# Decoder block, up projection: where halves are summed, what the convolution reads, and which engine makes the low parts

**Profiler page.** The page is one execution under the profiler, slowest core; times in us unless marked ns, Lnnn a source line. Parts: engine busy times, 40 slices in busy tenths (PEclk is TensorE's granted clock), DMA queues, the critical chain, the costliest instruction groups (busy, mean ns, idle before and its releaser), DMA issues.

```text
span 519.3 us, 10835 instructions; the slowest of 8 cores (508.9 to 519.3 us)
## 1 busy us (share of the span) xinstructions
PE 457.4 (88%) x3654; PEld 427.1 (82%) x3654; DVE 338.9 (65%) x533; ACT 262.7 (51%) x509; POOL 83.4 (16%) x80
## 2 busy tenths in 40 slices
PE   1999999989899999999999999994997877766982
PEld 0888688879899999998999999993987766655972
DVE  2357689675664564426887862224799999998642
ACT  3346898155544553466245331015777667765603
POOL 0001000000000000000000000010465666655400
PEclk9999999999999999999999999997899999996995
DMA  6981301493777666254202047992798878787401
GB/s 174 291 268 50 80 3 42 119 315 93 210 216 223 208 173 228 88 164 122 74 9 82 20 144 208 324 336 106 207 305 268 241 236 228 236 244 240 154 2 40
DMA packets 26005, 87.90 MB, mean 169 GB/s; under 512 B 2736, under 2 KB 4912, under 8 KB 25952
## 3 DMA queue, kind: packets, MB, share of 16 engines
q1 hardware_dynamic: 23856, 85.21, 54.0%
q10 hardware_dynamic: 2096, 2.00, 1.6%
HBM read 86.67 MB, written 0.52 MB: 168 GB/s over the span
## 4 chain that ended last, share of the span: by engine, by line
PE 66%; DVE 16%; issue 8%; DMA 5%; ACT 3%; POOL 1%; DVEq 1%; SPq 0%; ACTq 0%; POOLq 0%
PE psum_all L749 12%; PE psum_all L651 12%; PE psum_all L652 11%; PE psum_all L653 11%; PE psum_all L746 10%; DVE conv_v L1549 5%; PE psum_all L753 5%; DMA raw<-w_own 2%; DVE conv_g L1549 2%; DVE u_sum L1353 2%; DMA raw_r<-w_own 2%; DVE s_max L1446 1%; PE psum_all L922 1%; DMA raw<-xT 1%; DVE f_b L1557 1%
## 5 line engine op out<-in xcount | busy, mean ns | idle before, releaser
L1212 POOL TENSOR_TENSOR mix_lo_latent<-raw,mix_hi_latent 128x768 bf16<-128x768 f32 (+1 forms) x7 | 14.8, 2116 | 304.5 <-ACT mix_hi_latent L958 304.5
L651 PE MATMUL psum_all<-x_hi,ws_hi 128*128 128x512 f32 x112 | 44.7, 399 | 11.5 <-DVE ws_lo L1251 11.5
L746 PE MATMUL psum_all<-parts,mix_hi_own 128*128 128x260 f32 x240 | 36.9, 292 | 10.3 <-DVE mix_lo_own L1344 10.0
L1549 DVE SCALAR_TENSOR_TENSOR conv_v<-u_sum,par_sb,conv_v 128x128 f32<-128x128 f32 x44 | 44.2, 1004 | 2.6 <-DVE conv_v L1549 0.5
L652 PE MATMUL psum_all<-x_hi,ws_lo 128*128 128x512 f32 x112 | 44.2, 395 | 0.0
L653 PE MATMUL psum_all<-x_lo,ws_hi 128*128 128x512 f32 x112 | 44.1, 393 | 0.0
L746 PEld LDWEIGHTS psum_all<-parts,mix_hi_own 128*128 128x128 f32 x240 | 31.0, 188 | 12.6 <-issue 12.5
L651 PE MATMUL psum_all<-att_hi,ws_hi 128*128 128x260 f32 x128 | 36.8, 287 | 1.6 <-DVE q_rope L1421 1.6
L652 PE MATMUL psum_all<-att_hi,ws_lo 128*128 128x260 f32 x128 | 36.2, 283 | 0.0
L653 PE MATMUL psum_all<-att_lo,ws_hi 128*128 128x260 f32 x128 | 36.2, 283 | 0.0
L651 PEld LDWEIGHTS psum_all<-x_hi,ws_hi 128*128 128x128 f32 x112 | 21.4, 191 | 17.0 <-issue 12.6
(11 more groups left out here) (285 smaller groups left out, 1313.8 us busy)
## 6 DMA issues: line engine op xcount, KB each, us to landing
raw<-w_own SPq DMA_DIRECT2D x88, 512.0 KB, 5.1
raw_r<-w_own SPq DMA_DIRECT2D x46, 512.0 KB, 6.8
raw<-xT SPq DMA_DIRECT2D x8, 512.0 KB, 7.4
raw<-w_win SPq DMA_DIRECT2D x7, 512.0 KB, 6.0
raw<-x_tok SPq DMA_DIRECT2D x7, 512.0 KB, 4.0
raw_parts<-w_own SPq DMA_DIRECT2D x5, 512.0 KB, 4.7
own_x<-xT ACTq DMA_DIRECT2D x1, 520.0 KB, 17.2
pos_i<-pos ACTq DMA_DIRECT2D x1, 512.0 KB, 10.4
```

The source lines that it names most:

```text
L651: pe.matmul(ps_out, w_h, m_h, start=start, stop=False)
L746: pe.matmul(ps(t)[:, 0:2 * width], mix_hi[place][:, b, :], mixed[k][0], start=k == 0, stop=False)
L1212: nc.gpsimd.tensor_tensor(mix_lo[MIX_PLACE[m]][:, 0:n, :], mix_raw(s), mix_hi[MIX_PLACE[m]][:, 0:n, :].bitcast(F32), ALU.subtract).then_in ...
L1549: V.scalar_tensor_tensor(dst[:, :], u[:, tap:OWN + tap], prm("conv_w", (2 - tap) * 2 * FT + fc), dst[:, :], ALU.mult, ALU.add).then_inc(sm ...
```

**Old kernel.**

| what | before |
|---|---|
| time, median of 3 runs | 518.49 us |
| the profiled execution: its span on the slowest core | 519.3 us |
| spans of the 8 cores | 508.9 to 519.3 us, granted clock 0.968 to 0.978 |
| busy TensorE / VectorE / ScalarE / GpSimd | 457.4 / 338.9 / 262.7 / 83.4 us |
| 420 to 435 us, busy TensorE / VectorE / ScalarE / GpSimd | 11.06 / 14.38 / 10.62 / 8.93 of 15 us, DMA 238 GB/s |
| 465 to 480 us, the same | 8.43 / 13.19 / 9.66 / 8.31 of 15 us, granted clock 0.66 |
| bf16 copy of one f tile on VectorE, mean in 385 to 465 us | 0.244 us, x18 |

**Reference program.**

```python
h = _layernorm(DN_ALPHA * h + mixed, ln1_g[l], ln1_b[l])

u = h @ w_up[l]
u = lax.conv_general_dilated(
    u, conv_w[l][:, None, :].astype(u.dtype), window_strides=(1,),
    padding=[(CONV_WIDTH - 1, 0)],
    dimension_numbers=('NWC', 'WIO', 'NWC'),
    feature_group_count=2 * D_FF) + conv_b[l]
u_gate, u_val = u[..., :D_FF], u[..., D_FF:]
f = (jax.nn.silu(u_gate) * u_val) @ w_down[l]
h = _layernorm(DN_ALPHA * h + f, ln2_g[l], ln2_b[l])
```

**Change tried.** The second half is summed into the first in the PSUM bank itself, at the beginning of a step; the first tap on ScalarE and the other two on VectorE read PSUM. VectorE's taps are done once for a pair of tiles, in the order first tap gate, value, second tap gate, value. All low parts of weights are made by VectorE, in the other projections too. In the up projection five of the eight blocks are split, and three multiplied as float32. The lag of the steps that make the parts of f goes from 6 to 3, and GpSimd has a loop of its own with the product and the low part of f.

```diff
@@ -90,7 +90,7 @@
 
 PLAN = []
 
-UP_LAG = 6
+UP_LAG = 3
 
 DN_FIRST = 16
 
...
@@ -290,7 +290,7 @@
 
 
 
-MIX = {"cq": 6, "q": 6, "og": 8, "ga": 8, "gb": 8, "up": 6, "dna": 6, "dn": 8}
+MIX = {"cq": 6, "q": 6, "og": 8, "ga": 8, "gb": 8, "up": 5, "dna": 6, "dn": 8}
 LOOK, LOOK_UP, LOOK_DOWN = 3, 5, 5
 
 MIXED, MIX_COUNT = [], {}
...
@@ -320,13 +320,6 @@
 UP_SLAB, DOWN_SLAB = NSLAB - FT - 2 * FT, NSLAB - FT
 
 
-MIX_LOW = []
-_by = {"v": 0, "p": 0}
-for _m, _slab in enumerate(MIXED):
-    _turn = _m % 2 if UP_SLAB <= _slab < DOWN_SLAB + 8 else _m % 3 == 1 if _slab > DOWN_SLAB + 7 else 0
-    _e = "p" if _turn else "v"
-    _by[_e] += 1
-    MIX_LOW.append((_e, _by[_e]))
 
 
 class Chain:
...
@@ -586,8 +579,7 @@
 
         def mix_low(m):
 
-            e, n = MIX_LOW[m]
-            return sm["mix_lo_" + e], n
+            return sm["mix_lo_ok"], m + 1
 
         def mix_raw(s):
 
...
@@ -603,7 +595,7 @@
 
         def conv_done(n):
 
-            return sm["conv_ok"], 2 * (n + 1)
+            return free(tile("up", n))
 
         halves = [slice(0, HALF), slice(HALF, S)]
 
...
@@ -1054,6 +1046,10 @@
 
             for step, (name, n, banks, _) in enumerate(PLAN):
                 t = tile(name, n)
+                if name == "up":
+                    if n >= 4:
+                        ac.wait_ge(sm["u_ok"], n - 3)
+                    second(t, u_sum[n % 4][:, :])
                 for m in ahead(step):
                     mix_high(m)
                 if name == "cq":
...
@@ -1177,41 +1173,26 @@
                     second(t, y_part[n % 2][:, :], OWN)
                 elif name in ("up", "uf"):
 
-
+                    if n % 2 == 0 and 2 <= n <= 2 * FT:
+                        i = n // 2 - 1
+                        ac.wait_ge(*conv_done(2 * i))
+                        A.activation(conv_g[i % 2][:, :], conv_g[i % 2][:, :], ACT.Silu, bias=prm("conv_b", i)).then_inc(sm["silu_g"], 1)
                     if n < 2 * FT:
-                        if n >= 4:
-                            ac.wait_ge(*conv_done(n - 4))
-                        second(t, u_sum[n % 4][:, :])
-                    if 0 < n <= 2 * FT:
-                        i, val = divmod(n - 1, 2)
+                        i, val = divmod(n, 2)
                         fc = i + val * FT
                         if i >= 2:
                             ac.wait_ge(sm["f_ok"], i - 1)
-                        ac.wait_ge(*free(tile("up", n - 1)))
-                        u, w = u_sum[(n - 1) % 4][:, 0:OWN], prm("conv_w", 2 * 2 * FT + fc)
+                        ac.wait_ge(sm["u_ok"], n + 1)
+                        u, w = ps(t)[:, 0:OWN], prm("conv_w", 2 * 2 * FT + fc)
                         if val:
                             A.activation(conv_v[i % 2][:, :], u, ACT.Identity, bias=prm("conv_b", fc), scale=w).then_inc(sm["id_ok"], 1)
                         else:
                             A.activation(conv_g[i % 2][:, :], u, ACT.Identity, scale=w).then_inc(sm["id_ok"], 1)
                     if n % 2 and 3 <= n <= 2 * FT + 1:
-                        i = (n - 3) // 2
-                        ac.wait_ge(*conv_done(2 * i))
-                        A.activation(conv_g[i % 2][:, :], conv_g[i % 2][:, :], ACT.Silu, bias=prm("conv_b", i)).then_inc(sm["silu_g"], 1)
-                    if n % 2 == 0 and n >= UP_LAG:
-                        f_high((n - UP_LAG) // 2)
+                        f_high((n - 3) // 2)
 
         @block.gpsimd
         def _(po):
-            def mix_low_p(m):
-
-                po.wait_ge(sm["mix_hi_ok"], m + 1)
-                if mix_free(m):
-                    po.wait_ge(*mix_free(m))
-                s = MIXED[m]
-                n = MIX_COUNT[s]
-                nc.gpsimd.tensor_tensor(mix_lo[MIX_PLACE[m]][:, 0:n, :], mix_raw(s), mix_hi[MIX_PLACE[m]][:, 0:n, :].bitcast(F32),
-                                        ALU.subtract).then_inc(sm["mix_lo_p"], 1)
-
             def f_low(i):
                 po.wait_ge(sm["f_hi"], i + 1)
                 nc.gpsimd.tensor_tensor(f_parts[:, i, 1, :], f_sb[:, i, :], f_parts[:, i, 0, :].bitcast(F32), ALU.subtract).then_inc(sm["f_lo"], 1)
...
@@ -1221,18 +1202,12 @@
             for hf in range(2):
                 nc.gpsimd.tensor_tensor(ckv_sq[:, 0, halves[hf]], ckv_sq[:, 0, halves[hf]], ckv_sq[:, 1, halves[hf]], ALU.add).then_inc(sm["sq_sum"], 1)
 
-            for step, (name, n, _, _) in enumerate(PLAN):
-                for m in ahead(step):
-                    if MIX_LOW[m][0] == "p":
-                        mix_low_p(m)
-                if name in ("up", "uf") and n % 2 == 0 and 4 <= n <= 2 * FT + 2:
-
-                    i = (n - 4) // 2
-                    po.wait_ge(sm["silu_g"], i + 1)
-                    po.wait_ge(*conv_done(2 * i + 1))
-                    nc.gpsimd.tensor_tensor(f_sb[:, i, :], conv_v[i % 2][:, :], conv_g[i % 2][:, :], ALU.mult).then_inc(sm["f_ok"], 1)
-                if name in ("up", "uf") and n % 2 and n > UP_LAG:
-                    f_low((n - UP_LAG) // 2)
+            for i in range(FT):
+
+                po.wait_ge(sm["silu_g"], i + 1)
+                po.wait_ge(*conv_done(2 * i + 1))
+                nc.gpsimd.tensor_tensor(f_sb[:, i, :], conv_v[i % 2][:, :], conv_g[i % 2][:, :], ALU.mult).then_inc(sm["f_ok"], 1)
+                f_low(i)
 
         @block.vector
         def _(ve):
...
@@ -1342,7 +1317,7 @@
                 s = MIXED[m]
                 n = MIX_COUNT[s]
                 V.tensor_tensor(mix_lo[MIX_PLACE[m]][:, 0:n, :], mix_raw(s), mix_hi[MIX_PLACE[m]][:, 0:n, :].bitcast(F32),
-                                ALU.subtract).then_inc(sm["mix_lo_v"], 1)
+                                ALU.subtract).then_inc(sm["mix_lo_ok"], 1)
 
             halves_in = [0]
 
...
@@ -1366,9 +1341,12 @@
 
             for step, (name, n, banks, _) in enumerate(PLAN):
                 t = tile(name, n)
+                if name == "up":
+                    halves_in[0] += 1
+                    ve.wait_ge(sm["half"], halves_in[0])
+                    V.tensor_tensor(ps(t)[:, 0:NQ], ps(t)[:, 0:NQ], u_sum[n % 4][:, :], ALU.add).then_inc(sm["u_ok"], 1)
                 for m in ahead(step) if step else ():
-                    if MIX_LOW[m][0] == "v":
-                        mix_low_v(m)
+                    mix_low_v(m)
                 if name == "cq":
                     add_halves(t, cq[:, n, :], cq[:, n, :])
                 elif name in ("og", "ga", "gb"):
...
@@ -1536,23 +1514,23 @@
                             if i == 0:
                                 V.tensor_copy(parts_b[:, ks, :], own_x[:, ks, :]).then_inc(sm["parts_bf"], 1)
                 elif name in ("up", "uf"):
-                    if n < 2 * FT:
-                        u = u_sum[n % 4]
-                        add_halves(t, u[:, :], u[:, :])
-                    if 0 < n <= 2 * FT:
-
-                        i, val = divmod(n - 1, 2)
-                        fc = i + val * FT
-                        u, dst = u_sum[(n - 1) % 4], (conv_v if val else conv_g)[i % 2]
-                        ve.wait_ge(sm["id_ok"], n)
+                    if name == "up" and n % 2:
+
+                        i = n // 2
+                        both = ((tile("up", n - 1), i, conv_g[i % 2]), (t, i + FT, conv_v[i % 2]))
                         for tap in (1, 2):
-                            V.scalar_tensor_tensor(dst[:, :], u[:, tap:OWN + tap], prm("conv_w", (2 - tap) * 2 * FT + fc), dst[:, :],
-                                                   ALU.mult, ALU.add).then_inc(sm["conv_ok"], 1)
-                            if tap == 1:
-                                ve.wait_ge(sm["conv_ok"], 2 * n - 1)
-                    if n % 2 == 0 and n >= UP_LAG:
-
-                        i = (n - UP_LAG) // 2
+                            for val, (at, fc, dst) in enumerate(both):
+                                w = prm("conv_w", (2 - tap) * 2 * FT + fc)
+                                u = ps(at)[:, tap:OWN + tap]
+                                if tap == 1:
+                                    ve.wait_ge(sm["id_ok"], n + val)
+                                    V.scalar_tensor_tensor(dst[:, :], u, w, dst[:, :], ALU.mult, ALU.add).then_inc(sm["tap_ok"], 1)
+                                else:
+                                    ve.wait_ge(sm["tap_ok"], n + val)
+                                    V.scalar_tensor_tensor(dst[:, :], u, w, dst[:, :], ALU.mult, ALU.add).then_inc(sm["ev_v"], 1)
+                    if n % 2 == 0 and 4 <= n <= 2 * FT + 2:
+
+                        i = n // 2 - 2
                         ve.wait_ge(sm["f_ok"], i + 1)
                         V.tensor_copy(f_b[:, i, :], f_sb[:, i, :]).then_inc(sm["f_bf"], 1)
 
```

(4 more changed lines are left out.)

**Effect.** New time over old: 0.9658, so faster.

The changed kernel takes 500.78 us (median of four executions, three of them 500.29 to 500.93) against 518.11 us (also of four): the ratio is 0.9658, 95% interval 0.9637 to 0.9679, or 17.3 us less. The fourth execution took 549.66 us, with four cores at a lower granted clock (0.80 to 0.82), and is left out of the ratio. The forecast was 505.5 us, range 499 to 512.

What follows compares the result with a forecast made beforehand. VectorE was taken to bound the up projection at 4.57 us a pair of tiles; 9 us saved there plus 4 us behind the last tile made 13 us, so 505.5 us was forecast, range 499 to 512.

Steps and rivals of the forecast that it cites:

- Two terms of the sum: Gains forecast: 9 us over 22 pairs in the up projection, and about 4 us behind the last tile.
- The bound: Up projection: VectorE bounds it at 4.57 us a pair, and half of that time is not work of its own.
- The main cause: Up projection: value taps average 1.11 us under GpSimd's low part of 1.84 us; without it, about 0.4 us.
- All the more as they then read one SBUF operand and one from PSUM: Up projection: added support for taps falling to about 0.4 us, with no gain of its own given.
- The step that failed: Up projection, VectorE's pair: sums 0.57, taps 1.6, low parts 1.64, copy 0.24, GpSimd's small operations 0.1; 4.15 us in all.
- TensorE's 3.7 us a pair: Up projection: TensorE needs about 3.7 us a pair and so stays under VectorE's time.
- ScalarE's 3.5 us: Up projection: ScalarE needs about 3.5 us a pair and so stays under VectorE's time.
- The tail: Behind the last up-projection tile: TensorE resumes 6.6 us after VectorE's last tap; about 4 us go.
- The half-clock stretch: Behind TensorE's restart after the up projection: some of this stretch goes too, with no size of its own.
- the transfers might take a little back: Down projection: it gives nothing more, and transfers with less slack there may cost a little; no size given.
- The strongest way to the other side: Up projection: sums and taps on PSUM 0.2 us dearer each, pair 5.0 us, kernel 524 us; slower had chance 0.08.

**Why the prediction was right, and where its terms were off.**

The forecast was 505.5 us in a range of 499 to 512; 500.78 us was measured. Direction, stage and mechanism were right. Two terms of the sum were not, and in opposite directions: the up projection gave 19.5 us where 9 were forecast, and what lies behind it cost 0.9 us (2.1 us gained, 3.0 us lost) where it was to give 4 us. That the total is only 4.7 us off is in part luck.

- **The bound.** It said that VectorE bounds the up projection and that half of its time is not its own work. The first is right, the share is about a third: the two value taps took 2.30 us of a pair's 4.5 us before, and 0.80 us once GpSimd's large operation was gone.
- **The main cause.** GpSimd's low part of 1.84 us held up VectorE's taps as long as these had two operands in SBUF. With all low parts moved to VectorE and nothing else changed, the kernel went from 517.7 to 504.1 us, 13.7 us less where the whole change gave 17.3, although VectorE had 0.87 us of work more for each pair of tiles. In the changed kernel either half of the change cures most of the clash. With the taps back in SBUF and half of the low parts back on GpSimd the kernel took 512.7 us; with the low parts on VectorE 506.0 us; with the taps in PSUM 496.3 us; with both, as changed, 500.8 us. Of the 17.3 us gained, about 12 us are thus gone once both are undone. The remaining 5.4 us (518.2 to 512.7 us) belong to the rest of the change together: the fifth block in place of the sixth, the order of the taps, the lag, the low parts of the down projection. Of these only two were tried alone, in the changed kernel: with six blocks split it took 506.6 us, 5 to 6 us more, and with the down projection's low parts shared with GpSimd again 503.3 us, 2.5 us more. What the order of the taps and the lag are worth was not tried.
- **"All the more as they then read one SBUF operand and one from PSUM"** (the taps) was said in passing and priced at nothing. In the changed kernel it is the stronger half: of the two cures the PSUM operand is worth 16.5 us (512.7 to 496.3 us) where the low parts stay on GpSimd, and 5.2 us where they don't. And once the taps read PSUM, taking the low parts off GpSimd costs 4.5 us instead of bringing anything (496.3 against 500.8 us). Part of the change works against another part. What PSUM operands alone would give the kernel before was not tried. The Trainium skill, page "SBUF — State Buffer", section "Who interferes with whom", says that an instruction of VectorE with two inputs in SBUF contends with a GpSimd instruction that reads SBUF, and that one with at most one such input, outside the two-port modes, does not. The traces agree: under a GpSimd operation of 1.55 us the tap took 1.16 us with its input in SBUF and 0.35 us with it in PSUM.
- **The step that failed: 4.15 us for a pair of tiles on VectorE.** It measured 3.48 us. The step added up durations, and on VectorE these overlap: taps of 0.34 us start every 0.26 us, a low part of 0.82 us holds its successor for 0.73 us. Nine instructions of 4.05 us in sum pass in 3.49 us. That this sum is 4.05 us in the forecast too is a coincidence: it had four taps at 1.6 us, which took 1.36 us (0.40 us each was an average that still held some of the clash), and the bf16 copy at 0.24 us, which took 0.48 us beside GpSimd's product. TensorE's 3.7 us a pair was too high as well: with half of the low parts on GpSimd and the taps in PSUM a pair took 3.35 us, TensorE busy throughout. So was ScalarE's 3.5 us: in the changed kernel it is busy for about 2.9 us a pair (25.1 of 30 us).
- **The tail: 4 us forecast, about none kept.** From VectorE's last tap to TensorE's restart, the forecast's own measure, 6.6 us became 3.4 us, but the last tap now starts 2.4 us behind the last sum where it started 1.4 us behind it. So the stretch from the last sum to the last low part of f became 2.1 us shorter (6.4 to 4.3 us). That last low part takes 1.37 us where it needs 0.46 us alone, under VectorE's low part of weights: the clash is still there on TensorE's path. The half-clock stretch, of which some was to go, did not shrink: the granted clock is 0.50 (1.2 GHz) for 10.2 us before, from 468.8 us on, and for 10.2 us after, from 451.3 us on. TensorE had stood idle from 467.2 us before, and from 447.3 to 450.2 us after. Then the down projection took 3.0 us back, of which 2.3 us is a wait for residual sums: TensorE waits 3.3 us for them in all where it waited 1.0 us before. The sums stand behind low parts of weights in VectorE's order. The forecast had said that the transfers might take a little back; that was not tried. Giving GpSimd a share of these low parts again made it worse, 503.3 us, as VectorE's low part went from 1.22 to 3.36 us. What an order of VectorE's work with the residual sums first would give was not tried.
- **The strongest way to the other side** was that PSUM makes sums and taps 0.2 us dearer each. It did not happen: 0.290 for 0.284 us a sum, 0.34 for 0.35 us a tap.

**What to carry to other kernels.**

When an instruction's mean is a multiple of its twin's, look at what another engine ran at that time: here one with two SBUF inputs waited out a whole GpSimd operation, and one with an input in PSUM did not. Either moving the work away or moving an operand away cures such a clash, but price each alone: with the operand moved, moving the work cost 4.5 us here. And price a sequence on VectorE by the distances of its starts in the timeline, not by the sum of its durations.

**What the runs showed of the hardware.**

- The loser of such a clash waits to the end of the other's instruction, whichever began first: a tap of 0.35 us took 1.83 us under GpSimd's low part of 1.83 us, and GpSimd's product took 1.04 us in place of 0.46 us under VectorE's low part of 0.95 us. The bf16 copy of 0.21 us, with a single input in SBUF, is held up too (0.48 us under the product). This is the exclusive lock that the Trainium skill, page "SBUF — State Buffer", section "Who interferes with whom", tells of for two-port modes.
- Such waits follow on each other. With the down projection's low parts shared again, VectorE's low part of 1.22 us took 3.36 us: begun at 453.84 us, it ended 1.08 us after GpSimd's, which ended at 456.12 us. GpSimd's own, 2.38 us alone, took 2.85 us, as VectorE's previous one ran until 453.91 us. Each waited for one instruction of the other's.
- VectorE's sum with both its first input and its output in PSUM costs 0.290 us for 130 columns, 0.006 us over the one that wrote SBUF.
